# Seven of eleven attention token tiles are projected during the last recurrence, and scores get two pairs of PSUM banks

**Profile.** The page is one execution under the profiler, slowest core; times in us unless marked ns, Lnnn a source line. Parts: engine busy times, 40 slices in busy tenths (PEclk is TensorE's granted clock), DMA queues, the critical chain, the costliest instruction groups (busy, mean ns, idle before and its releaser), DMA issues.

```text
span 2556.7 us, 59801 instructions; the slowest of 8 cores (2539.6 to 2556.7 us)
## 1 busy us (share of the span) xinstructions
PE 2148.9 (84%) x23196; PEld 1275.3 (50%) x23196; DVE 1381.5 (54%) x2958; ACT 1087.1 (43%) x2119; POOL 584.9 (23%) x696
## 2 busy tenths in 40 slices
PE   0768777678887788877897996999999999999994
PEld 0334444445444344443443443666666666666662
DVE  2555566556565465643565348666631166665457
ACT  2676567555654455532455126333310033333124
POOL 0333334323332333312343330100001000001000
PEclk9988799878998898967996998999999999999997
DMA  5332234333332233262000332644444544444644
GB/s 125 80 79 43 62 82 99 74 88 68 84 60 43 47 56 51 35 129 51 11 1 3 65 54 51 107 71 72 66 63 72 96 76 74 72 72 65 106 85 142
DMA packets 62134, 177.90 MB, mean 70 GB/s; under 512 B 11968, under 2 KB 20832, under 8 KB 58880
## 3 DMA queue, kind: packets, MB, share of 16 engines
q0 software_dynamic: 41088, 139.15, 32.3%
q1 hardware_dynamic: 20768, 34.93, 4.1%
HBM read 300.40 MB, written 12.79 MB: 122 GB/s over the span
## 4 chain that ended last, share of the span: by engine, by line
PE 68%; DVE 11%; ACT 10%; issue 7%; DMA 2%; POOL 1%; DVEq 0%; ACTq 0%; SPq 0%; POOLq 0%
PE pIPa L718 12%; PE pIPb L718 11%; PE pVB L718 10%; PE pPS L718 7%; PE pVA L718 6%; PE pVC L718 6%; PE pR L718 5%; PE pVB L719 4%; PE pVA L719 3%; PE pR L719 2%; PE pVC L719 2%; DVE WT L1711 2%; ACT WT L1267 1%; ACT P L1366 1%; DMA S_s<-swkv_in 1%
## 5 line engine op out<-in xcount | busy, mean ns | idle before, releaser
L718 PE MATMUL pIPa<-hT,wsl 128*128 128x512 bf16 (+2 forms) x960 | 215.4, 367 | 19.9 <-DMA wsl<-w_rw 7.4
L718 PE MATMUL pIPb<-hT,wsl 128*128 128x512 bf16 (+2 forms) x880 | 194.9, 358 | 2.6 <-DVE carry_p L1597 1.4
L1711 DVE TENSOR_TENSOR WT<-pVB,WT 128x512 bf16<-128x512 f32 (+1 forms) x131 | 89.3, 681 | 157.0 <-PE pVB L719 142.8
L2077 POOL DMA_DIRECT2D wsl<-w_up x88 | 46.5, 531 | 550.4 <-PE pIPa L718 133.8
L718 PE MATMUL pVB<-h1T,wsl 128*128 128x354 bf16 (+1 forms) x1056 | 164.1, 312 | 2.9 <-DVE acc L1972 2.9
L719 PE MATMUL pVA<-Lk,WT 64*64 64x64 bf16 (+1 forms) x2624 | 76.1, 200 | 77.5 <-ACT WT L1267 74.4
L718 PEld LDWEIGHTS pIPa<-hT,wsl 128*128 128x128 bf16 x960 | 76.6, 104 | 119.1 <-issue 71.2
L718 PEld LDWEIGHTS pVB<-h1T,wsl 128*128 128x128 bf16 x1056 | 101.9, 97 | 59.8 <-issue 3.2
L719 PEld LDWEIGHTS pVA<-Lk,WT 64*64 64x64 bf16 (+1 forms) x2624 | 59.2, 113 | 137.7 <-issue 137.5
L1264 ACT CAST Lk<-pVA 128x512 bf16<-128x512 f32 (+1 forms) x164 | 94.8, 578 | 58.1 <-PE pVA L719 57.1
L2063 POOL DMA_DIRECT2D wsl<-w_rw x98 | 57.4, 588 | 264.6 <-PE pIPa L718 137.5
(11 more groups left out here) (594 smaller groups left out, 5193.3 us busy)
## 6 DMA issues: line engine op xcount, KB each, us to landing
wsl<-w_rw POOLq DMA_DIRECT2D x98, 512.0 KB, 5.8
wsl<-w_up POOLq DMA_DIRECT2D x88, 512.0 KB, 5.2
wsl<-w_dn POOLq DMA_DIRECT2D x64, 352.0 KB, 5.6
xt<-xseq SPq DMA_DIRECT2D x16, 1024.0 KB, 6.4
wsl<-w_out POOLq DMA_DIRECT2D x16, 512.0 KB, 5.3
wab<-w_att POOLq DMA_DIRECT2D x5, 1024.0 KB, 23.2
h1T<-w_dn POOLq DMA_DIRECT2D x12, 352.0 KB, 17.5
y_main<-RB SPq DMA_DIRECT2D x8, 352.0 KB, 2.4
```

Of the source, the lines that this page charges most:

```text
L718: return pe.matmul(out, lhsT, rhs, start=start, stop=stop)
L1711: dve.tensor_tensor(dst, c3(VB.at(("B", k) + K)[:, :], NCH)[:, :, 64:64 + C], WT[(k - 1) % 2][:, :, 1, 0:C], ALU.add).then_inc(*s.inc("dve ...
L2077: pool.dma_start(out=wsl[slot][:], in_=w_up[x[1]]).then_inc(*s.inc("w_slot%d" % slot, ("ld",) + x, by=16))
```

**Old kernel.**

- time, median of 3 runs: 2555.32 us
- profiled execution: its time / its span on the slowest core: 2558.23 us / 2556.7 us
- spans of the eight cores: 2539.6 to 2556.7 us
- TensorE matmul busy: 2148.9 us (84%)
- VectorE busy: 1381.5 us (54%)
- ScalarE busy: 1087.1 us (43%)
- GpSimd busy: 584.9 us (23%)

**Reference program.**

```python
p = x @ lp['w_in']
p_att, p_rw = p[..., :ATT_COLS], p[..., ATT_COLS:]
q, k, v = split_cols(p_att, ATT_SIZES)               # 1024 + 128 + 128 columns
q = rope(q.reshape(B, T, ATT_HEADS, HEAD_DIM), pos)
k = rope(k.reshape(B, T, ATT_KV_HEADS, HEAD_DIM), pos)
...
s = jnp.einsum('bnqkgd,bnskd->bnkgqs', qc, kb, preferred_element_type=jnp.float32) * ATT_SCALE
p = sink_softmax(s, sinks)                            # max, exp, sum with the sink, divide
o = jnp.einsum('bnkgqs,bnskd->bnqkgd', p.astype(v.dtype), vb)
...
o, wkv_last = wkv7_scan(rh, decay, kh, vh, -kk, kk * ah, wkv0)   # sequential over the tokens
...
mixed = jnp.concatenate([att, rw_out], axis=-1) @ lp['w_out']
```

**Modification.** Tiles 6, 7, the sample and 8 to 11 get their projections, rotations and turns as a new kind of item ("A") in the mixer's rounds, one projection piece a round from round 294 on. The remaining four tiles (12 to 15) are projected in the attention's slots, six slots apart from slot 2 on; the units of attention stand one a slot from slot 0. Scores alternate between two pairs of banks (pVB and the former pIPa and pIPb, now one tensor pIP). Turned queries get one buffer a tile, for tiles 8 to 15 in the room of the weight slots, so the loads of the output projection's first four weight blocks wait for scores. Attention's weights are loaded in two steps, the small inputs (cache, sinks, sample tables) inside the rounds.

```diff
-    return BASE[3] + (74 + 4 * q if q < 4 else 98 + 2 * (q - 4))
+    return BASE[3] + (72 + 2 * q if q < 4 else 98 + 2 * (q - 4))
...
+ATILES = [6, 7, "s"] + list(range(8, 16))
+NEARLY = ATILES[0:7]
+A_AT = BASE[3] + 80
+def att_steps():
+    out, order = {}, []
+    for t in NEARLY:
+        order += [("kv", t, 0)] + ([("q", t, i) for i in range(4)] if t != 6 else [])
+    for n, (what, t, i) in enumerate(order):
+        if what == "kv":
+            out.setdefault(A_AT + n + 2, []).append(("kt", t, 0))
+        elif i % 2 == 1:
+            out.setdefault(A_AT + n + 2, []).append(("qt", t, i // 2))
+    out.setdefault(A_AT + 5, []).append(("setup", 6, 0))
+    out.setdefault(A_AT + 7, []).append(("ck", 6, 0))
+    for n, x in enumerate(order):
+        out.setdefault(A_AT + n, []).append(x)
+    return out
...
-    table = [V, R, Q, L, H, X, T, P]
+    for at, items in att_steps().items():
+        for what, t, i in items:
+            put(A, at, ("A", what, t, i))
+    table = [V, R, Q, L, H, X, T, P, A]
...
-    for t in ATILES:
-        start[t] = at
-        at += 1 if t == 6 else 4
...
-            free = max(free, s0 + 7)
-            place[x] = free
-            free += 1
+    start = {t: 2 + 6 * n for n, t in enumerate(ATILES[len(NEARLY):])}
+    place = {}
+    for x in AUNITS:
+        place[x] = max(len(place), start.get(x[0], -7) + 7)
...
-             "VB": Ring([psum["pVB"][:, :]]), "RT": Ring([psb[2], psb[3], psb[4]]), "all": Ring(psb)}
+             "VB": Ring([psum["pVB"][:, :]]), "TT": Ring(psb[6:8]), "PJ": Ring(psb[2:3]), "RT": Ring(psb[3:5]), "SC": Ring([psum["pVB"][:, :], psum["pIP"][:, :]]), "all": Ring(psb)}
...
+    for t_ in range(8, 16):
+        qT[t_] = at("qT_%d" % t_, 1056 + 2048 * (t_ - 8), [128, 1024], BF16)
...
     def pc_ring(gi, q):
-        return RINGS["IP"] if gi == 3 and q >= 4 else RINGS["VC"]
+        return RINGS["IP"] if gi == 3 else RINGS["VC"]
...
+    def att_ring(t):
+        return RINGS["IP"] if t in NEARLY else RINGS["PJ"]
+    def turn_ring(t):
+        return RINGS["TT"] if t in NEARLY else RINGS["RT"]
...
-            for w in s.need("pool", ("wo_used", f - NWB) if f >= NWB else ("used", len(PROJ) - 4 + f) if f < 2 else ("q", 7, 1)): pool.wait_ge(*w)
+            for w in s.need("pool", ("wo_used", f - NWB) if f >= NWB else ("sc",) + att_units_of(9 + 2 * f)[-1]): pool.wait_ge(*w)
...
-        def load_att():
-            for w in s.need("pool", ("tr", 2, 3, 7), ("tr", 1, 3, 7), ("hp", 3, 15), ("bon", 3, 7), ("x", 3, "lor2", -1), ("lor", 3, 2, "act"), ("XVb", 3, 7), ("xnb", 3, 3)): pool.wait_ge(*w)
-            for blk in (4, 0, 1, 2, 3):
+        def load_att(blks, *before):
+            for w in s.need("pool", *before): pool.wait_ge(*w)
+            for blk in blks:
...
+                elif th == "Q" and (gi, u, k) == (3, 0, 0):
+                    load_att((0, 1, 2, 3), ("hp", 3, 15), ("xnb", 3, 3), ("bon", 3, 7), ("x", 3, "lor2", -1), ("lor", 3, 2, "act"), ("XVb", 3, 7))
+                elif th == "Q" and (gi, u, k) == (3, 1, 0):
+                    load_att((4,), ("tr", 2, 3, 7), ("tr", 1, 3, 7))
```

More of the change, by code:

```diff
@@ L196, in norm_rounds @@
     return at
+ATILES = [6, 7, "s"] + list(range(8, 16))
[15 more added lines that the diff above has]
+    return out
 def rounds():
-    V, R, Q, L, H, T, X, P = ({} for _ in range(8))
+    V, R, Q, L, H, T, X, P, A = ({} for _ in range(9))
     def put(d, at, item):
@@ L292, in att_slots @@
 def att_slots():
-    slots, start, at = {}, {}, 0
+    slots = {}
     def put(i, item):
         slots.setdefault(i, []).append(item)
-    for t in ATILES:
-        start[t] = at
-        at += 1 if t == 6 else 4
-    free = 0
+    start = {t: 2 + 6 * n for n, t in enumerate(ATILES[len(NEARLY):])}
     place = {}
-    for t in ATILES:
-        s0 = start[t]
-        for v, x in enumerate(att_units_of(t)):
-            free = max(free, s0 + 7)
-            place[x] = free
-            free += 1
+    for x in AUNITS:
+        place[x] = max(len(place), start.get(x[0], -7) + 7)
     end = max(place.values()) + 3
@@ L314, in att_slots @@
                 put(i, ("sc", x))
+        for x, p in place.items():
             if i == p + 1:
-                slots.setdefault(i, []).insert(0, ("nr", x))
-        for t in ATILES:
-            s0 = start[t]
+                put(i, ("nr", x))
+        for t, s0 in start.items():
             if i == s0:
                 put(i, ("kv", t))
-            if t != 6 and s0 <= i < s0 + 4:
+            if s0 <= i < s0 + 4:
                 put(i, ("q", t, i - s0))
@@ L328, in att_slots @@
                 put(i, ("pv", x))
-        for t in ATILES:
-            s0 = start[t]
+        for t, s0 in start.items():
             if i == s0 + 2:
                 put(i, ("kt", t))
-            if t != 6 and i == s0 + 4:
+            if i == s0 + 4:
                 put(i, ("qt", t, 0))
-            if t != 6 and i == s0 + 6:
+            if i == s0 + 6:
                 put(i, ("qt", t, 1))
@@ L536, in build @@
     h2c = at("h2c", 128992, [128, 16, GT], BF16)
-    MA = at("MA", 145376, [128, 8, YC], BF16)
-    reg = Region(169952, 201696)
+    MA = at("MA", 169952, [128, 8, YC], BF16)
+    reg = Region(186880, 200192)
+    Pf = [reg.take("P%d" % i, [128, 4, 192]) for i in range(2)]
+    Pn = [reg.take("Pn%d" % i, [128, 4, 192], BF16) for i in range(2)]
+    PT = [reg.take("PT%d" % i, [128, 2, 512], BF16) for i in range(2)]
+    reg = Region(145376, 169952)
     tA = [reg.take("ropeA%d" % i, [128, 512]) for i in range(2)]
@@ L541, in build @@
     qtok = [reg.take("qtok%d" % i, [128, 1024], BF16) for i in range(2)]
[L542 to L546, removed]
+    ktb = [reg.take("ktb%d" % i, [128, 128], BF16) for i in range(2)]
     kT_seq = reg.take("kT_seq", [128, 10 * 128], BF16)
+    kT_s = reg.take("kT_s", [128, 128 + TS], BF16)
+    reg.at = 161760
+    vt_s = reg.take("vt_s", [128, 2, 128], BF16)
     vt_seq = reg.take("vt_seq", [128, 10, 128], BF16)
-    kT_s = reg.take("kT_s", [128, 128 + TS], BF16)
-    vt_s = reg.take("vt_s", [128, 2, 128], BF16)
+    cs_one = reg.take("cs_s_t", [128, 128])
+    ktok = {t: reg.take("ktok_%s" % t, [128, 128]) for t in (15, "s")}
+    vtok = {t: reg.take("vtok_%s" % t, [128, 128]) for t in (15, "s")}
+    qT = {"s": reg.take("qT_s", [128, 8 * TS], BF16), 7: at("qT_7", att_low, [128, 1024], BF16)}
     ck = reg.take("ck", [128, 128])
@@ L553, in build @@
     ckb = reg.take("ckb", [128, 128], BF16)
[L554 to L557, removed]
     sink = reg.take("sink", [128, 12])
@@ L687, in queries, with room_free @@
         return 0 if c == "s" else (c - 2 * t) * 512
+    def att_ring(t):
+        return RINGS["IP"] if t in NEARLY else RINGS["PJ"]
+    def turn_ring(t):
+        return RINGS["TT"] if t in NEARLY else RINGS["RT"]
+    RINGS["TT"].held = {0: ("B", 6, 3, 7), 1: ("B", 6, 3, 7)}
+    def room_free(t):
+        return {7: [("pa", 3, 7)], "s": [("pc", 3, 3)]}.get(t, [("q", 7, 1)])
     def turned_queries(t):
-        q_ = qT[ATILES.index(t) % 3]
+        q_ = qT[t]
         return q_[:, 0:8 * TS].rearrange("p (c h t) -> p c h t", c=1, h=8) if t == "s" else q_[:, :].rearrange("p (c h t) -> p c h t", c=2, h=8)
     def turned_from(t, j):
-        p4 = RINGS["RT"].at(("qt", t, j))[:, :].rearrange("p (h t) -> p h t", h=4)
+        p4 = turn_ring(t).at(("qt", t, j))[:, :].rearrange("p (h t) -> p h t", h=4)
         if t == "s":
@@ L707, in tile_back @@
         return ATILES[i - n] if i >= n else None
-    ROPES = [x for now in ASLOTS for x in now if x[0] == "kv" or (x[0] == "q" and x[2] % 2 == 1)]
+    ROPES = [(what, t) + ((i,) if what == "q" else ()) for now in ROUNDS for th, what, t, i in now if th == "A"]
+    ROPES = [x for x in ROPES + [x for now in ASLOTS for x in now] if x[0] == "kv" or (x[0] == "q" and x[2] % 2 == 1)]
     def rope_at(t, j):
@@ L959, in norm, with att_kv, att_q, att_kt @@
                 r_.then_inc(*s.inc("pe_done", ("pg",) + K))
+        def att_kv(t):
+            rows = rows_of(t)
+            src, ready = att_input(t)
+            pb, free = att_ring(t).take(("kv", t))
+            for w in s.need("pe", ("wab", 4), *ready, *free): pe.wait_ge(*w)
+            for kc in range(16):
+                r_ = mm(pb[:rows, 0:256], src(kc), wab[:, 4, kc, :], kc == 0, kc == 15)
+            r_.then_inc(*s.inc("pe_done", ("kv", t)))
+        def att_q(t, i):
+            rows = rows_of(t)
+            src, _ = att_input(t)
+            j = i // 2
+            if i % 2 == 0:
+                pb, free = att_ring(t).take(("q", t, j))
+                for w in s.need("pe", ("wab", 2 * j), ("wab", 2 * j + 1), *free): pe.wait_ge(*w)
+            pb = att_ring(t).at(("q", t, j))
+            for kc in range(8 * (i % 2), 8 * (i % 2) + 8):
+                r_ = mm(pb[:rows, :].rearrange("p (b n) -> p b n", b=2), src(kc), wab[:, 2 * j:2 * j + 2, kc, :], kc == 0, kc == 15)
+            if i % 2 == 1:
+                r_.then_inc(*s.inc("pe_done", ("q", t, j)))
```

(142 more changed lines are left out.)

35 lines of the change are left out of this document (8 added, 27 removed).

**Outcome.** Slower: a run takes 3.4% more time than it did.

The change made the kernel slower: 1.0343 times the time before, with a 95% interval of 1.0311 to 1.0376. Runs in which one die ran at a lower clock than the other are left out of the ratios; the others took 2641.69, 2644.32 and 2649.77 us after, against 2553.98, 2555.32 and 2562.92 us before (medians of those: 2644.32 and 2555.32 us, 89 us apart).

A forecast was written before the change was run, and what follows sets the result against it. The prediction took TensorE to bound attention while tiles are projected, and latency between hops to bound the last recurrence. Its terms, 60 + 4 - 27 - 5 = 32 us less, gave 2523 us, range 2495 to 2548.

The forecast's parts named there:

- 4.2 us a slot, some 160 us in all: 60 us less: Attention, 220 us before: 36 units of scores and softmax, one a slot, with 35 us of projections, would take 60 less.
- Two pairs of banks as relief: Attention's slots: with one pair the next scores wait for the exponentials; two pairs were to relieve that.
- 27 us for the moved matmuls: Rounds: about half of 54.5 us of moved TensorE work fits into waits; the rest, 25 to 28 us, adds.
- 5 for late weights: Rounds: k, v weights issued last may stall the first projection, and the recurrence behind it, 5 to 8 us.
- 4 for the hidden small loads: Start of attention: the four loads of small inputs it waited for are hidden, about 4 us gained.
- the effect on the clock: Rounds: the dense moved matmuls should raise the clock, which was 0.50 in the last recurrence; no time given.
- The way to end slower: Each moved piece delays a hop fully, attention's slots stay near 5 us: 40 gained against 55 + 8 lost, about 2575 us.

**Why the prediction was wrong.**

Forecast were 2523 us (2495 to 2548) and about 32 us saved; measured were 2644 us and 89 us lost. In what follows a step is the time from one unit of attention written to the next, 35 in all, and a slot is the plan's place for one unit.

**The main cause: in each slot VectorE takes the maximum of the new scores before it divides the unit before.** The change moved the division of a unit behind the scores of the next one. VectorE keeps its program order, so the division, ready 5.1 us earlier, waited for the next maximum; that needed scores, which on TensorE stood behind the transposes of an older unit, and those needed that unit's division. One unit at a time went round: 6.97 us a step on core 1 in place of 5.30. With only that order put back in the changed kernel the time fell from 2644.32 to about 2584 us, 60 us of the 89, and the steps from 243.5 to 179.9 us. With only that order put into the kernel before, it took 2607.87 us in place of about 2555.

**The step that failed: "4.2 us a slot, some 160 us in all: 60 us less".** The prediction read the slots as plan and durations, and argued that two pairs of banks free the next scores from the exponentials. It noticed that TensorE meets its work in program order, and never asked the same of VectorE, where the diff changed the order. The stage it meant, from attention's first projection to the output projection, took 219.7 us before; after the change, from the first scores to the output projection, it took 259.6 us. This term missed by about 100 us with its sign: 39.9 us more in place of 60 less.

**Even with the order put back the term was too good.** The stage then took 195.8 us, 23.9 us less than before the change, in place of 60 less. A price near 4.2 us held only for slots without projections: the last full ones took 4.35 to 4.58 us. But the kernel before already ran its last slots in 4.2 to 4.5 us, with one pair of banks, and the steps that carried the four remaining tiles took up to 9.0 us; the mean of all 35 was 5.14 us. With the projections of those tiles nearly all cut as well the 35 steps went only from 179.9 to 174.9 us. Two things were read from the traces of that cut, and not isolated by a run: the clock was lower without the matmuls, and TensorE waited 16.1 us in place of 5.1 us for the one bank that the change leaves to these projections (none before). Before the change TensorE was busy 157.25 us of the steps' 186 at a mean clock of 0.85; with seven tiles moved and the order put back 134.45 us at 0.69; with the others cut too 120.41 us at 0.50. The 0.50 in these windows is the lower of the two levels, 1.2 GHz, and 1.00 is 2.4 GHz; the mean of a long window lies between them. The Trainium skill, "TensorE: Matmul & The Clock Gate", section "What's actually happening", says that the clock is at one of these two rates by how busy TensorE has been recently. The trace agrees: the projections that looked like the load of the slots had kept the clock up, and a unit's transposes (4 matmuls of 128 columns) took 0.58 us at 0.50 and 0.39 us at 1.00.

**Two pairs of banks as relief: wrong.** In either order one pair and two pairs gave the same: 240.6 against 243.5 us of steps with the division second, 179.5 against 179.9 with it first. With two pairs and the division first, TensorE reached the next scores 0.47 us after the exponentials had ended, held by its own products with v, so a bank was free by then in any case. The second pair had a price that the prediction left out: its banks had been the projections' own, and TensorE waited 5.1 us, in four tiles, for the one that was left to them.

**The rounds: the second step that failed, in size.** Foreseen were 27 us for the moved matmuls, on the ground that half of their 54.5 us fit into gaps, plus 5 for late weights, less 4 for the hidden small loads: 28 us more. From the start of the last recurrence to the end of the rounds it took 119.0 us in place of 75.4, so 43.6 us more, and 45.9 us more with the order of the division put back. The direction and the effect on the clock were as told, the share that fits was not. The gaps had been judged by 10 us in which TensorE was busy 5.03; over the whole last recurrence it was busy 37.68 of 52.50 us, on core 1. Inside the recurrence 34.0 us of moved matmuls lengthened it by 16.1 us while the clock rose from 0.53 to 0.88. The other 28.8 us ran behind the recurrence, beside the output norms, and lengthened that stretch by 26.9 us: nearly nothing was absorbed there. The late weights held the first projection for 1.8 to 7.2 us over the cores, within reach of the 5 foreseen. No run took the moved pieces out again, so this split is read from the traces. With the right order on VectorE the change thus pays 46 us in the rounds and gets 24 us back in attention, and the kernel stays at 1.0122 of the one before (1.0063 to 1.0182), outside the forecast range all the same.

**The way to end slower** that was named had slots near 5 us and 63 us lost in the rounds, 2575 us. It had 40 us gained in attention, and the kernel with the order put back has 24 gained and 46 lost, 2584 us: near in total, with both terms smaller. It is not the kernel as changed; the loop through VectorE was not among the rivals.

**What to carry to other kernels.**

In a software pipeline over engines that keep their program order, finish the old unit on an engine before an instruction that waits for the new one. Write the loop down for every engine, not only for the bottleneck: an instruction of 0.16 us in the wrong place cost 60 us here. Before moving dense matmuls out of a latency-bound stage, ask what clock the stage runs at without them. When work moves from one stage to another, measure both stages between the same two events before and after, and count the gaps over the whole stage that shall take it in. And when a diff only swaps the place of two items in a plan, treat it as a change of its own.

**What the runs showed of the hardware that was not expected.**

Removing 172 of 192 projection matmuls from the slots saved 5.0 us of 179.9. TensorE's busy time fell by 14.0 us only, while the granted clock over the stretch went from 0.69 to 0.50, and its wait for the bank of the projections rose from 5.1 to 16.1 us. In the last recurrence the reverse: with 34.0 us of projections between its hops it ran at a clock of 0.88 where it had run at 0.53, and took 16.1 us longer. Behind the recurrence the clock rose too, from 0.69 to 0.94, and 28.8 us of projections added 26.9 us.
